# A matrix-vector product summed over rows on VectorE, instead of reduced along them

## The edit

The pieces of w_ada are laid out on the host the other way round: a piece now holds 128 inputs (partitions) by 2048 outputs (columns), and sixteen pieces make one of the eight outputs. DVE multiplies a piece by the 128 numbers of silu(c) that belong to it, one for each partition (a column of `c_col`), and adds it to an accumulator `ada_acc` of 128 x 2048; the first of sixteen only multiplies. The new step "ada_turn" then sums over the partitions on PE: 16 matmuls with 128 x 128 of the accumulator as weights and one column of ones moving, into 16 columns of bank 6. It stands two pieces behind the sixteenth product, and "ada_put", which adds the bias out of PSUM into `mod`, three pieces behind it (before: one). `c_row`, the step "c_turn", the DRAM tensor and its two DMAs are gone. The accumulator takes the space of `c_row`, and the size and the number of the loads of w_ada are the same.

```diff
             if a % 16 == 15:
-                out.append((i + 1, ("ada_put", a // 16)))
+                out += [(i + 2, ("ada_turn", a // 16)), (i + 3, ("ada_put", a // 16))]
...
-FIRST_STEPS = [("turn_x", 0), ("c_turn",), ("split_x", 0), ("first_split",), ("turn_x", 1), ("split_x", 1), ("split_x", 2)]
+FIRST_STEPS = [("turn_x", 0), ("split_x", 0), ("first_split",), ("turn_x", 1), ("split_x", 1), ("split_x", 2)]
...
-        elif kind in ("turn", "c_turn"):
+        elif kind in ("turn", "ada_turn"):
             take(s, 6)
...
-    c_row = sb("c_row", [P, D])
+    ada_acc = sb("ada_acc", [P, CHUNK_ELEMS])
...
             if n == RAW - 1:
-                freed(sp, ("c_turn",), 0)
-                sp.dma_start(c_dram.rearrange("a (k p) -> (a k) p", p=P), c_flat).then_inc(sem["c_out"], 16)
-                sp.wait_ge(sem["c_out"], 16)
-                sp.dma_start(c_row[:, :], c_dram.to_broadcast([P, D])).then_inc(sem["c_in"], 16)
                 load_consts()
...
-                elif kind == "c_turn":
-                    ps = full(act, s, l)
-                    act.activation(c_flat, ps[0:KT, 0:P], ACT.Copy).then_inc(free_sem(s, l), 1)
...
-                elif kind == "c_turn":
-
-                    pe.wait_ge(sem["setup_dve"], 3)
+                elif kind == "ada_turn":
+
+                    pe.wait_ge(sem["ada_done"], at("ada_done", 16 * s[1] + 15, l))
                     ps = bank_for(pe, s, l)
-                    pe.matmul(ps[0:KT, 0:P], c_col[:, 2, :], ident, start=True, stop=True)\
-                        .then_inc(full_sem(s, l), 1)
+                    for k in range(KT):
+                        ins = pe.matmul(ps[:, k:k + 1], ada_acc[:, k * P:(k + 1) * P], ones[:, 0:1], start=True, stop=True)
+                    ins.then_inc(full_sem(s, l), 1)
...
                 elif kind == "ada":
 
                     i = s[1]
-                    n = l * ADA_PIECES + i
-                    ring = slot["ada", n]
-                    if n == 0:
-                        dve.wait_ge(sem["c_in"], 16)
-                    dve.wait_ge(sem[f"raw{ring}"], at(f"raw{ring}", ("ada", n), 0, 16))
-                    dve.tensor_tensor_reduce(out=raw[:, ring, :], in0=raw[:, ring, :], in1=c_row[:, :], scale=1.0,
-                                             scalar=0.0, op0=ALU.mult, op1=ALU.add,
-                                             accum_out=mod[:, n // KT, n % KT:n % KT + 1]).then_inc(sem["ada_done"], 1)
+                    j, k = i // 16, i % 16
+                    piece = ("ada", l * ADA_PIECES + i)
+                    ring = slot[piece]
+                    dve.wait_ge(sem[f"raw{ring}"], at(f"raw{ring}", piece, 0, 16))
+                    if k == 0:
+                        if j or l:
+                            full(dve, ("ada_turn", (j - 1) % 4), l if j else l - 1)
+                        ins = dve.tensor_scalar(ada_acc[:, :], raw[:, ring, :], c_col[:, 2, k:k + 1],
+                                                None, ALU.mult)
+                    else:
+                        dve.wait_ge(sem["ada_done"], at("ada_done", i - 1, l))
+                        ins = dve.scalar_tensor_tensor(out=ada_acc[:, :], in0=raw[:, ring, :],
+                                                       scalar=c_col[:, 2, k:k + 1], in1=ada_acc[:, :],
+                                                       op0=ALU.mult, op1=ALU.add)
+                    ins.then_inc(sem["ada_done"], 1)
                 elif kind == "ada_put":
-
-                    dve.wait_ge(sem["ada_done"], at("ada_done", 16 * s[1] + 15, l))
-                    j = l * 4 + s[1]
-                    chain.link(dve.tensor_tensor(mod[:, j, :], mod[:, j, :], ada_bias[:, j, :], ALU.add))
-                    if j == 7:
-
+                    turned = ("ada_turn", s[1])
+                    ps = full(dve, turned, l)
+                    at_mod = slice(l * 4 + s[1], l * 4 + s[1] + 1)
+                    dve.tensor_tensor(mod[:, at_mod, :], ps[:, 0:KT].rearrange("p (a k) -> p a k", a=1),
+                                      ada_bias[:, at_mod, :], ALU.add)\
+                       .then_inc(free_sem(turned, l), 1)
+                    if (l, s[1]) == (DEPTH - 1, 3):
+
+                        freed(dve, turned, l)
                         chain.link(dve.scalar_tensor_tensor(out=mod[:, 7, :], in0=mod[:, 7, :], scalar=1.0,
                                                             in1=ada_bias[:, 8, :], op0=ALU.add, op1=ALU.mult))
```

More of the change, by code:

```diff
@@ L568, in first_block @@
     names = list(tally.order) + ["act_chain", "dve_chain", "pool_chain", "x_in0", "x_in1", "x_in2", "x_in3",
-                                 "par_in", "consts", "setup_act", "setup_dve", "rel_out", "rel_in", "bias", "c_out",
-                                 "c_in"]
+                                 "par_in", "consts", "setup_act", "setup_dve", "rel_out", "rel_in", "bias"]
     for name in names:
@@ L617, in first_block @@
     lam_in, lam_junk = o_c[:, 0:DEPTH, :], o_c[:, 2, :]
-    c_flat = o_c[0:KT, 2, 0:P]
     onehot, rel_rows = s_buf[0:REL_BUCKETS, 0, :], nope_k[:, :, :].rearrange("p k c -> p (k c)")
     psum = [ctx.enter_context(nc.psum_tensor(f"b1_ps{b}", [P, 512], F32)) for b in range(8)]
-    c_dram = nc.dram_tensor("c_row_dram", [1, D], F32, kind="Internal").ap()
     rel_dram = nc.dram_tensor("rel_rows_dram", [P, 4 * REL_LEN], F32, kind="Internal").ap()
@@ L2744 @@
     assert late.shape[1] == N_LATE
-    w_ada = np.concatenate([a["w_ada_2"][0].T, a["w_ada_final_2"].T]).reshape(8 * KT, P, D)
+    w_ada = np.concatenate([a["w_ada_2"][0].reshape(KT, P, 6, D).transpose(2, 0, 1, 3),
+                            a["w_ada_final_2"].reshape(KT, P, 2, D).transpose(2, 0, 1, 3)]).reshape(8 * KT, P, D)
     b_ada = np.concatenate([a["b_ada_2"][0], a["b_ada_final_2"], a["g_final_2"]]).reshape(9, KT, P).transpose(2, 0, 1)
```

## The program it belongs to

```
for l in range(2):                      # first block
    h = rms_norm(x, norm_g[l]);  proj = h @ w_in[l]
    ... three kinds of attention over 256 tokens ...
    x = x + mixed @ w_out[l]
x = rms_norm(x, final_norm_g)
mod  = silu(c) @ w_ada + b_ada          # 6 x 2048
modf = silu(c) @ w_ada_final + b_ada_final   # 2 x 2048
# second block: attention and experts, with norms scaled and shifted by mod and modf
```

## The kernel as it stood

| what | value |
|---|---|
| median of 3 runs | 2325.86 us (2325.4 to 2326.16) |
| profiled execution | 2325.4 us, span 2323.6 us |
| clock of TensorE granted, mean | 0.988 of 2.4 GHz |
| PE busy in the span | 2164.6 us, 93% |
| DVE busy | 1376.7 us, 59% |
| ACT busy | 727.5 us, 31% |
| L1335, products of "ada" on DVE | 128 of 2281 ns, 292.0 us |
| L1218, tail splits on DVE | 292 of 1218 ns, 343.8 us |
| DMA | 761.82 MB, mean 328 GB/s |

### Profiler output for the unedited kernel

The page is one execution under the profiler, slowest core; times in us unless marked ns, Lnnn a source line. Parts: engine busy times, 40 slices in busy tenths (PEclk is TensorE's granted clock), DMA queues, the critical chain, the costliest instruction groups (busy, mean ns, idle before and its releaser), DMA issues. The chain is left out here.

```text
span 2323.6 us, 35590 instructions
## 1 busy us (share of the span) xinstructions
PE 2164.6 (93%) x14439; PEld 1634.7 (70%) x14439; DVE 1376.7 (59%) x2161; ACT 727.5 (31%) x1317; POOL 37.3 (2%) x62
## 2 busy tenths in 40 slices
PE   7999999999999999899999979998888989888886
PEld 5799999888999998798898755554444444444443
DVE  6778889987787899765565553333333333333334
ACT  5444555545345544566555320000000000000001
POOL 0000000000000000020000000000000000000000
PEclk9999999999999999999999989999999999999998
DMA  9788777888887778664344269999999999999996
GB/s 351 306 325 313 288 264 292 331 331 321 325 309 275 257 291 336 265 248 150 135 146 140 96 282 430 428 431 432 429 430 432 429 430 432 429 430 431 430 429 286
DMA packets 72674, 761.82 MB, mean 328 GB/s; under 512 B 8128, under 2 KB 11248, under 8 KB 13936
## 3 DMA queue, kind: packets, MB, share of 16 engines
q1 hardware_dynamic: 72416, 759.47, 81.4%
q10 hardware_dynamic: 144, 0.79, 0.1%
HBM read 757.27 MB, written 2.96 MB: 327 GB/s over the span
## 5 line engine op out<-in xcount | busy, mean ns | idle before, releaser
L1218 DVE TENSOR_TENSOR s_w_tail<-s_raw,s_w_head 128x1024 fp32r<-128x1024 f32 x292 | 343.8, 1218 | 17.8 <-ACT s_w_head L828 16.7
L1007 PE MATMUL b_ps<-s_h_head,s_w_head 128*128 128x256 f32 x1184 | 341.2, 288 | 0.0
L828 ACT ACTIVATE s_w_head<-s_raw 128x1024 fp32r<-128x1024 f32 x292 | 294.3, 1051 | 144.0 <-DMA s_raw<-in_w 91.0
L1008 PE MATMUL b_ps<-s_h_tail,s_w_head 128*128 128x256 f32 x1184 | 334.8, 283 | 0.0
L1009 PE MATMUL b_ps<-s_h_head,s_w_tail 128*128 128x256 f32 x1184 | 334.7, 283 | 0.0
L1335 DVE CUSTOM_DVE_ANT_0 s_raw<-s_raw,s_c_row 128x2048 f32<-128x2048 f32 x128 | 292.0, 2281 | 3.2 <-DMA s_c_row<-c_row_dram 3.2
L2442 PE MATMUL b_ps<-s_raw,s_window 128*64 128x256 f32 x2048 | 227.6, 380 | 38.7 <-DMA s_raw<-in_w_up 20.7
L2442 PEld LDWEIGHTS b_ps<-s_raw,s_window 128*64 128x64 f32 x2048 | 155.2, 137 | 116.2 <-issue 30.6
L1007 PEld LDWEIGHTS b_ps<-s_h_head,s_w_head 128*128 128x128 f32 x1184 | 226.7, 191 | 5.6 <-issue 5.3
L1008 PEld LDWEIGHTS b_ps<-s_h_tail,s_w_head 128*128 128x128 f32 x1184 | 226.9, 192 | 0.2
L1009 PEld LDWEIGHTS b_ps<-s_h_head,s_w_tail 128*128 128x128 f32 x1184 | 226.7, 191 | 0.0
(11 more groups left out here) (357 smaller groups left out, 3468.4 us busy)
## 6 DMA issues: line engine op xcount, KB each, us to landing
s_raw<-in_w SPq DMA_DIRECT2D x198, 1024.0 KB, 5.5
s_raw<-in_w_ada SPq DMA_DIRECT2D x128, 1024.0 KB, 6.0
s_raw<-in_w_gate SPq DMA_DIRECT2D x16, 4096.0 KB, 32.8
s_raw<-in_w_up SPq DMA_DIRECT2D x16, 4096.0 KB, 30.7
s_raw<-in_w_down SPq DMA_DIRECT2D x32, 2048.0 KB, 26.9
s_down<-in_w_down SPq DMA_DIRECT2D x16, 2048.0 KB, 27.6
s_spare<-in_w_gate SPq DMA_DIRECT2D x8, 4096.0 KB, 32.9
s_down<-in_w_gate SPq DMA_DIRECT2D x8, 4096.0 KB, 32.9
```

Source lines behind the costliest of these rows:

```text
L828: act.activation(w_head[:, g % SPLITS, cols], raw[:, ring, cols], ACT.Copy)\
L1007: pe.matmul(out, head, m_head, start=first, stop=False, skip_group_check=True)
L1008: pe.matmul(out, head, m_tail, start=False, stop=False, skip_group_check=True)
L1218: dve.tensor_tensor(w_tail[:, g % SPLITS, cols], raw[:, slot["w", g], cols], w_head[:, g % SPLITS, cols].bitcast(F32), ALU.subtract)\
```

## A guess before measuring

The prediction took PE's own instructions to bound the first block. From the profiled 2325.4 us it added 28.7 for the turns and 13.6 for clock falls, less 4.1 at the start: 2363.6 us, range 2345 to 2378.

## On the chip

Slower: a run takes 1.5% more time than it did.

The changed kernel takes 2361.89 us (median of 4 runs, 2359.22 to 2364.84), the one before 2325.97 in the same comparison: a ratio of 1.0154, 95% interval 1.0142 to 1.0167, or 35.9 us more. The forecast was 2363.6, within 2345 to 2378. The profiled execution has a span of 2358.5 us, 34.9 more than before.

The account below looks back on a forecast made before the run.

Parts of the forecast that it names:

- What bounds the kernel: First block: PE's own instructions set the pace, so added PE work costs its full pitch and saved DVE work brings nothing.
- Rival (d): First block: PE only looks full and DVE sets the pace, so the turns fall into spare time; 2311.0 us, chance 0.08.
- What PE gets: Eight turns on PE: 256 added records at 0.112 us each, set by the weight load, uncovered; 28.7 us more.
- Rival (b): Turns on PE: loads of a pair overlap, 0.055 us a record, and no clock falls; 2335.4 us, chance 0.07.
- What the step waits for: At the turns: the accumulator and bank 6 are ready in time, so PE's waiting costs nothing.
- What the clock does: Behind the eight turns: few moving columns let PE's clock fall, four short falls and two long; 13.6 us more.
- Rival (a): At the turns: weight loads keep the clock up, so no falls; 2350.0 us, chance 0.26.
- Rival (c): At the turns: every one brings a long clock fall, with no gain at the start; 2381.7 us, chance 0.07.
- The start: Kernel start: without c's row through DRAM, PE passes s_diag 4.1 us earlier, still waiting there with the clock falling behind.
- DVE: DVE after the start: longer products cost 8.4 us, short first products save 8.6; off the path, 0.
- The end of the block: End of the first block: two small DVE operations, 0.5 us, fit into 0.9 us before ACT ends; cost 0.

Follow-up runs that it names:

- the kernel with one matmul: Changed kernel with one matmul a turn (16 moving columns) instead of sixteen, so the sums are incomplete; 2322.69 us, ratio 0.9988 to the kernel before.
- the spread version: Changed kernel with each turn's 16 one-column matmuls put singly among the next weight piece's matmuls (two at a time where these have 512 columns); 2350.68 us.
- the wide one: Changed kernel with 128 moving columns of ones instead of one in each of a turn's 16 matmuls; 2348.95 us, ratio 1.0100 to the kernel before.
- the later reduction alone: Kernel before, with only DVE's first reduction moved behind the last part of h_tail and the row's DMAs left in SP's queue; 2324.31 us, ratio 0.9995.

## Review

### Why the prediction was right, and where it was off

The runs split the 35.9 us three ways. Loads: 26.3 us for 240 records between the kernels with one and with sixteen wide matmuls, so 28.0 for 256. Clock: 12.9 us between the wide and the narrow matmuls. All the rest: the kernel with one matmul is 3.2 us faster than before and pays 16 x 0.109 = 1.7 us for its own records, so 5.0 gained. 28.0 + 12.9 - 5.0 = 35.9; the sum closes because the terms are differences of the same runs. The differences are uncertain by 2 us (the rest) to 5 us (the clock), by the intervals of the ratios. The forecast had 28.7 + 13.6 - 4.1 = 38.2.

- **What bounds the kernel.** Right: PE's added work came out at its full pitch, and DVE's changes did not show. Rival (d), DVE as the hidden pace, would have put the changed kernel at 2311.0; it falls.
- **What PE gets**, 28.7 us: 28.0 by the runs, 29.1 in the timeline with 1.1 us of lowered clock in it. The reading that the load and not the columns sets the pitch, taken from 36 against 128 columns, held for one column. The Trainium skill ("TensorE: Matmul & The Clock Gate", section "LDWEIGHTS (loading the stationary operand)") says that a weight load takes a time by its columns, columns / 1.2 ns, whatever the contraction; as an estimate that is 107 ns for 128, and the measured 109 ns agrees. Rival (b), overlapping loads, asked for 0.055 a record and would have given 2335.4; it falls, and the spread version shows that a load does not hide beside wide matmuls either. The prediction turned the Trainium skill's figure of 25 ns for up to 64 moving columns (same page, section "Back-to-back issue gap") into an estimate of 6.4 us for the turns. The Trainium skill gives this figure there for the isolated gap of a matmul, and says that in a stream of pairs of load and matmul both set the spacing. This case agrees with the latter: 109 ns a record, each with fresh weights.
- **What the step waits for.** Right: no wait of PE from 100 to 900 us. DVE waited for a turn twice, 1.5 us in all, without effect.
- **What the clock does**, 13.6 us: 12.9 by the runs. In the traces the changed kernel takes 909.1 us from "low_norm" at 96.75 to the end of the block, the wide one 896.7 from 97.43, so 12.4 more. In the profile it is four short falls and two long ones, as taken. That the count agrees is in part luck: nothing in the rows of before said which turns would fall, the other executions of the kernel ranged over 5.6 us, and the profile shows two turns without one. The direction was argued from a stretch near 1357.9 us with 32 moving columns. That was weak evidence, for PE came to that stretch out of a wait of 5.75 us, and the clock was at 1.2 GHz before its first matmul:

```profile
1354.30:1357.90 3.60, 0.00 (x0) 0.00 (x0) 3.15 (x16) 3.59 (x3) 0.07 (x1) 0.50 1.17 316
```

The wide version shows it directly. Rival (a), the loads keep the clock up, would have given 2350.0: its time is that of the wide and the spread version, where the clock does stay up, but not that of the changed kernel. Rival (c), every turn a long fall and no gain at the start, falls on both counts.
- **The start**, -4.1 us: mis-sized, about -5.0 by the runs, which hold all else in the change as well. The chain on DVE came out as worked: PE at s_diag at 54.12 in the kernel with one matmul, 4.4 earlier, against 54.5 forecast. In the changed kernel it was 53.40, of which about 0.5 may be x that landed earlier in this execution. The step that failed is the last. "PE still waits there, some 4 us, and the clock still falls behind it" held, but the fall is 3.4 us instead of 6.9, where the forecast took it as unchanged. In the long fall PE was busy 5.43 us, in the short one 3.40, so at half speed they lose 2.7 and 1.7: another 1.0 us gained. With it PE is at "low_norm" 5.35 us earlier (97.47 against 102.82). At the start a long fall thus loses less than the 3.4 us that the prediction gives it, since PE stands idle in a part of it. Of the 5.35, and 0.6 for the wait of the earlier trace rows that is gone, the turns with one matmul take back 1.7, and the block ends 4.2 earlier, at 967.50. The span is only 2.7 shorter: the second block loses some again, and has a fall at 1140.6 that the trace of before does not have. Why it comes there was not tried. A wait of 1.08 us for a tail split at the piece before was not foreseen; it should cost nothing, as PE waits for s_diag behind it anyway.
- **DVE**: the scalar_tensor_tensor took 2343 ns against 2.35 us, the first product 1278 against 1.2, no effect on the time, as forecast.
- **The end of the block.** Right. The timeline of the changed kernel, to be held against the earlier trace rows:

```profile
1004.88 0.17 DVE L1340 TENSOR_TENSOR mod<-b_ps,s_ada_bias 128x16 f32<-128x16 f32 x1
1005.08 0.18 DVE L1346 SCALAR_TENSOR_TENSOR mod<-mod,s_ada_bias 128x16 f32<-128x16 f32 x1
...
1005.68 0.19 ACT L855 ACTIVATION_READ_ACCUMULATOR s_p_t<-x_tokens 128x1 f32 x1
```

DVE is done at 1005.26, ACT at 1005.87.

What sets the length of a fall the forecast left open, and in the traces it goes with the place where the fall begins, not with the length of the wait. At s_diag it was long in three kernels: in the one before it began at 57.1, 1.4 us before PE went on, in the spread one 1.6 and with the later reduction alone 1.5 before. It was short in the six others, where it began 0.2 to 1.3 us after PE had gone on. The waits were 3.63, 3.95 and 5.29 us ahead of the long falls, 3.56 to 3.94 ahead of the short ones. So the second fall did not come right behind its wait, as the prediction read the earlier trace rows, but began in it. The turns have the same order: the long falls of the sixth and the eighth began 1.4 and 0.9 us before the next matmul, the short ones from 0.1 before it to 1.0 after. This is an order seen in 15 falls; no run was made to test it.

What stays open: why the fifth and the seventh turn bring no fall, and what decides where a fall begins. The eight turns have the same instructions, and no run here tells them apart.

### What to carry to other kernels

Before moving a reduction across partitions onto a busy PE, count its weight loads: a matmul with fresh 128 x 128 f32 weights cost two records of 0.109 us each here, with one moving column or with 128, and work saved on an engine that is not the bound pays nothing back. A row of 16 such narrow matmuls cost again half as much through the clock; where they must be there, give them columns to move or stand them singly among wide ones (12.9 and 11.2 us back here). And when a change brings its own small gain, look whether the old form can have it alone: two DMAs on another queue and one reduction moved gave 4.7 us without any turn.

### What the hardware showed that was not expected

- 127 useless columns a matmul made the kernel 12.9 us faster, at an unchanged pitch (3.49 us for 32 records with 1 and with 128 columns).
- A row of 1.71 us of narrow matmuls brought no clock fall in eight places, one of 3.49 us brought one in six of eight.
- A write of 8 KB in SP's queue, behind the first loads of weights, was answered only after 15.4 us (8.82 to the read's issue at 24.18, has the latter); from ACT's queue the read followed 6.05 us behind the write (8.04 to 14.09), with the first loads of weights on their way as well. That 6.05 is an upper end, since ACT did other work in between. The write in the kernel before:

```profile
8.82 0.34 SPq L773 DMA_DIRECT2D c_row_dram<-s_o_c  x1
```

- The fall of the clock behind s_diag was 6.8 us after a wait of 3.95 us (spread) and 3.4 us after one of 3.93 (one matmul): it was long where it began 1.4 us or more before PE went on.
